# Two of the first four loads of an eight-core encoder kernel moved from SyncE's DMA queue to ScalarE's

## The chip, the cores and the metric

The kernel runs on all 8 cores of one Trainium2 chip, one program per core, each with its own data. The time is the device time of the slowest core in microseconds, taken over several runs; below also the "span", the time from the first to the last instruction of a core in one profiled execution.

## What is computed

One layer of a streaming encoder over a 1024-token prompt and 8 short running streams, all in float32. Cut to what matters here:

```
n = rmsnorm(x, g_mix)                       # x / sqrt(mean(x*x) + eps) * g_mix
g_a, g_b, g_c = sigmoid(n @ w_in[...])      # three gates
y_a = (s_b * causal_dwconv(s_c * s_h)) @ w_sc_out          # short convolution
y_b = group_norm(ssd_scan(...) * silu(z)) @ w_ssm_out      # Mamba-2 scan
y_c = silu(layernorm(causal_dwconv(c_a * sigmoid(c_g)))) @ w_cf_out
h = x + (g_a * y_a + g_b * y_b + g_c * y_c) @ w_o
h = h + (silu(u_a) * u_b) @ w_down          # u = causal_dwconv(rmsnorm(h) @ w_up)
h = h + (p @ w_ple_proj) * sigmoid(rmsnorm(h) @ w_ple_gate)
y = rmsnorm(h, g_final)
```

The first products of the kernel are columns of `n @ w_in`, so what they need is x, the gain g_mix, and the first columns of w_in.

## The kernel before

**Work and tiles.** Each core takes 128 of the prompt's tokens, one running stream, and the tokens before its window that the convolutions and the scan need. Features lie on the 128 partitions: x is `h_res`, 8 feature blocks (KD) of T = 176 columns each, 128x1408 in float32. Weights come as tiles of 128x1024 (512 KB, eight 128x128 blocks) from HBM, each used by eight matmuls that add into one PSUM bank. A ring of NR = 8 buffers `w_raw0` to `w_raw7` holds them; about 230 tiles are read in one order (UNITS, TILES). float32 matmuls stand twice in the trace, so the eight of a tile are 16 records.

**Who loads.** SyncE (SP) issues the weight tiles in order; from tile 8 on it waits before each issue until TensorE has finished the tile whose buffer is written again (`tile_mm`). Between tiles 6 and 20 it also issues 8 pieces of `xp`, the tokens of the prefix, 449 KB each. ScalarE (ACT) issues the gain columns of the table (`tab`, 4 KB) first and, after the second half of x has landed, the rest of the table (388.5 KB).

**How it begins.** SP's first four DMAs are: first half of x (352 KB, semaphore x_in0), first half of weight tile 0 (256 KB, w_first), second half of x (x_in1), second half of tile 0 (w_in0); then tile 1 and so on. Below, these four are called x0, w0a, x1 and w0b, and tile 1 is w1. TensorE does 12 matmuls on ones (L707, 24 records), then four matmuls of tile 0 on x0 and w0a (`gx` is x times the gain, made by VectorE), then four on the squares of x0 for the norm (L689, the function norm_w), then waits for w0b and does the other four of tile 0, then one more matmul for the norm (the schedule's step norm_w), then w1. The root of the norm is applied to the results of the first four tiles afterwards, so that these tiles need not wait for it.

**ScalarE at the start.** After the 4 KB load it loads the table of the root function (L911), waits for x_in0 and squares x0, waits for x_in1, issues the rest of the table, and squares x1. GpSimd copies columns of x once both halves are there, and the state columns once the table is.

The order of all later work is one list, SCHEDULE, that every engine follows. The change does not touch it.

Of the kernel before, what the change touches and what calls it, by code (L numbers as in the profile page):

```python
# [12 lines left out]
P = 128  # L13
# [3 lines left out]
KD = D // P  # L17
# [16 lines left out]
T = FAR + TS + NEAR + MAIN  # L34
# [289 lines left out]
def build(nc, A, O, scratch):  # L324
    with ExitStack() as ctx:
        sems = {}

        def S(name):
            if name not in sems:
                sems[name] = ctx.enter_context(nc.semaphore(name))  # L330
            return sems[name]
# [9 lines left out]
        def take(name, cols, dt=F32):  # L341
            where[name] = top[0]
            top[0] += -(-cols * 4 // 32) * 32
            return at(name, cols, where[name], dt)
# [3 lines left out]
        w_raw = [take(f"w_raw{s}", D) for s in range(NR)]  # L348
        w_lo = [at(f"w_lo{s}", D, w_at + s * D * 4, F32R) for s in range(NR)]
        tab, cst = take("tab", NTAB), take("cst", NCST)  # L350
        h_res, nf = take("h_res", KD * T), take("nf", KD * T)
# [91 lines left out]
        def chunk(t, k, w, lo=0, hi=None):  # L443
            return t[:, k * w + lo:k * w + (w if hi is None else hi)]
# [5 lines left out]
        def norm_cols(i):  # L450
            return M if i == 0 else MO

        def by_head(ap, n):
            return ap.rearrange("p (h n) -> p h n", h=n)
# [7 lines left out]
        def width(n):  # L462

            kind = UNITS[n][0]
            return T if kind in ("cfg", "cfa") else CW if kind == "C" else SX if kind in ("sc_c", "sc_h") else MO if kind in ("dn", "pp", "pg") else M
# [47 lines left out]
        def conv_width(ci):  # L513
            return CBW if ci < 4 else XH + W
# [40 lines left out]
        @block.sync  # L555
        def _(sp):
            def heads_of(hh, lo, hi):

                rows = scratch[0][:, lo:hi].rearrange("(j r) n -> r j n", r=2)[hh]
                return rows.unsqueeze(0).to_broadcast([64, XJ, hi - lo])  # L560

            half, wh = KD * T // 2, KD * P // 2
            for b in range(2):
                sp.dma_start(h_res[:, b * half:(b + 1) * half], A["xw"][:, b * half:(b + 1) * half]).then_inc(S(f"x_in{b}"), 16)
                sp.dma_start(w_raw[0][:, b * wh:(b + 1) * wh], A["w"][0, :, b * wh:(b + 1) * wh]).then_inc(S("w_in0" if b else "w_first"), 16)
            for q, (n, i, nk, k0) in enumerate(TILES):
                if q == 0:
                    continue
                if q >= NR:

                    sp.wait_ge(S("tile_mm"), q - NR + 1)
                sp.dma_start(w_raw[q % NR][:, 0:nk * P], A["w"][q, :, 0:nk * P]).then_inc(S(f"w_in{q % NR}"), 16)
                if 6 <= q < 6 + 2 * KD and q % 2 == 0:
                    b = (q - 6) // 2
                    sp.dma_start(chunk(xp, b, W, TS, TS + PX + PRE), A["xp"][:, b * (PX + PRE):(b + 1) * (PX + PRE)])\
                        .then_inc(S(f"xp_in{b}"), 16)
                if q == 15:
                    sp.dma_start(cst[:, 0:P], A["cst"][:, 0:P]).then_inc(S("ident_in"), 16)
                    sp.dma_start(dt_mask[:, :], A["dt_mask"]).then_inc(S("mask_in"), 16)
                if q == FIRST_TILE[U_POST + 18]:  # L580
                    sp.wait_ge(S("e_row"), 1)
                    sp.dma_start(scratch[0], e_row[0:HEADS, :]).then_inc(S("e_out"), 16)
                    sp.dma_start(scratch[1], c_row[0:HEADS, :]).then_inc(S("e_out"), 16)
                if q == FIRST_TILE[U_POST + 20]:
                    sp.wait_ge(S("e_out"), 2 * 16)
                    for hh in range(2):
                        sp.dma_start(by_head(e_small[64 * hh:64 * hh + 64, :], XJ), heads_of(hh, 0, SM)).then_inc(S("e0_in"), 16)
                for b in range(2):
                    if q == FIRST_TILE[U_POST + (30, 39)[b]]:

                        sp.wait_ge(S("hs_ps" if b else "xr_lo"), 1)
                        for g in (2 * b, 2 * b + 1):
                            rows = scratch[1][g * HG:(g + 1) * HG, :].rearrange("h n -> (h n)")
                            sp.dma_start(diff[g][:, :], rows.unsqueeze(0).to_broadcast([P, HG * P])).then_inc(S("sums_in"), 16)
                if q == FIRST_TILE[U_POST + 34]:
                    sp.wait_ge(S("m0_y"), 1)
                    sp.wait_ge(S("xr_hi"), 1)
                    for hh in range(2):
                        sp.dma_start(by_head(e_main[64 * hh:64 * hh + 64, :], XJ), heads_of(hh, SM, SM + P)).then_inc(S("e1_in"), 16)
                if q == FIRST_TILE[U_PRE + 1]:  # L600
                    sp.dma_start(cst[:, P:NCST], A["cst"][:, P:NCST]).then_inc(S("cst_in"), 16)
                if q == FIRST_TILE[UNIT["x", 0]]:
                    sp.dma_start(tab[:, TAB["g_ffn"]:NTAB], A["tab"][:, TAB["g_ffn"]:NTAB]).then_inc(S("tab_late"), 16)
                for b in range(4):
                    lo, hi = b * INNER // 4, (b + 1) * INNER // 4
                    if q == FIRST_TILE[U_POST + 40 + 3 * b]:
                        sp.wait_ge(S("hs_new"), 1)
                        sp.dma_start(O["ssm"][:, lo:hi], h_str[:, lo:hi]).then_inc(S("out_hs"), 16)
                    if q == FIRST_TILE[UNIT["ua", 1 + 3 * b]]:
                        sp.wait_ge(S("h_end"), 1)  # L610
                        sp.dma_start(O["ssm"][:, INNER + lo:INNER + hi], h_win[:, lo:hi]).then_inc(S("out_he"), 16)
            sp.wait_ge(S("st_ff"), 2 * FK)
            sp.wait_ge(S("st_sc"), 1)
            sp.wait_ge(S("st_cf"), 1)
            sp.wait_ge(S("st_xbc"), 24)
            sp.dma_start(O["st"][:, :], states[:, :]).then_inc(S("out_st"), 16)
            for piece in (0, 2):
                cols = slice(Y_PIECES[piece][0] * MO, Y_PIECES[piece][1] * MO)
                sp.wait_ge(S("y_done"), piece + 1)
                sp.dma_start(O["y"][:, cols], y_out[:, cols]).then_inc(S(f"out_y{piece}"), 16)  # L620
            for name in ("out_hs", "out_he"):
                sp.wait_ge(S(name), 4 * 16)
            for name in ("out_st", "out_y0", "out_y1", "out_y2"):
                sp.wait_ge(S(name), 16)
# [277 lines left out]
        def _(act):  # L902
# [3 lines left out]
            def load(dst, src, name):  # L906
                act.dma_start(dst, src).then_inc(S(name), 16)
# [5 lines left out]
            def root(out, src, idx, scale=1.0):  # L913
                act.wait_ge(S(ST_PS), idx + 1)
                A_(out, src, ACT.Sqrt, bias=eps[:, 0:1], scale=scale).then_inc(S(ST_OUT), 1)

            load(tab[:, 0:KD], A["tab"][:, 0:KD], "g_in")
            half = KD * T // 2
            act.wait_ge(S("consts"), 1)
            root_table()  # L920
            for b in range(2):
# [4 lines left out]
            for step in SCHEDULE:  # L926
# [44 lines left out]
                elif kind == "E" and evac_engine(arg[0]) == "act":  # L971
# [3 lines left out]
                    w = width(n)  # L975
# [66 lines left out]
                elif kind == "cE":  # L1042
# [3 lines left out]
                    pb, cv, w = pre[ci % 2], conv[ci % 2], conv_width(ci)  # L1046
# [117 lines left out]
                elif kind == "norm_h":  # L1164
                    i, = arg
                    w = norm_cols(i)
                    root(rstd[:, 0:w], PS[:, 5 + i, 0:w], STAT[f"norm_h{i}"])
                elif kind == "ff_tap":

                    half, m = arg  # L1170
# [702 lines left out]
```

## Time and profile before

| | us |
|---|---|
| median of 3 runs | 745.4 |
| the three runs | 745.35, 745.4, 829.42 |
| the profiled execution's own time | 744.82 |
| its span, slowest core (2; cores 4 and 7 show the same) | 743.0 |
| spans of the eight cores | 740.4 to 743.0 |
| TensorE busy in the span | 731.9 (99%) |
| VectorE, ScalarE, GpSimd busy | 427.1, 256.0, 160.7 |

The granted clock of TensorE is at its upper level (2.4 GHz; 0.997 to 0.999 in the cores' means) from the first slice to the last. Engines in the rows: PE is TensorE's matmul, PEld its weight load, SPq and ACTq the queue sides of SyncE and ScalarE, which issue DMAs. A row of the timeline has start, duration, engine, line, operation, output and inputs, count, and in brackets how long the engine stood idle before it and what ended that.

### The profile page before, as it was taken

The numbers are of one execution on the slowest core, as the hardware profiler recorded it, in microseconds if no ns is written. First come the engines' busy times: TensorE is split into PE (matmuls) and PEld (weight loads), VectorE is DVE, ScalarE is ACT, GpSimd is POOL, SyncE is SP. The second block draws the span as 40 slices with busy tenths as digits, with TensorE's granted clock in tenths as the row PEclk, the third lists the DMA queues.
The fourth block names the chain that finished last, engine by engine and source line by source line (L and its number), as shares of the span: only waits on it lengthen the run. The fifth ranks groups of instructions, "written<-read, shape, count | busy, mean of one in ns | idle before, by whom it ended". The sixth has DMA issues, their size and how long they took to land.

```text
span 743.0 us, 13648 instructions; the slowest of 8 cores (740.4 to 743.0 us)
## 1 busy us (share of the span) xinstructions
PE 731.9 (99%) x5455; PEld 722.6 (97%) x5455; DVE 427.1 (57%) x948; ACT 256.0 (34%) x457; POOL 160.7 (22%) x248
## 2 busy tenths in 40 slices
PE   9999999999999999999999999999999999999996
PEld 8999999999999999999999999999899999999996
DVE  4245963356978778778776303377712456653135
ACT  3233343365342233233324353156500333231032
POOL 1000100022533433433403014463000022220000
PEclk9999999999999999999999999999999999999999
DMA  8999982110020111111127576896676899899972
GB/s 242 327 313 320 266 288 64 29 58 30 30 57 29 29 58 29 29 58 30 30 82 232 171 210 239 242 337 228 207 249 225 233 327 316 270 256 249 282 203 111
DMA packets 42334, 129.75 MB, mean 175 GB/s; under 512 B 6624, under 2 KB 10528, under 8 KB 42144
## 3 DMA queue, kind: packets, MB, share of 16 engines
q1 hardware_dynamic: 41552, 127.07, 55.2%
q10 hardware_dynamic: 720, 1.82, 0.7%
q8 instruction: 43, 0.70, 0.4%
q14 instruction: 19, 0.16, 0.1%
HBM read 125.72 MB, written 3.15 MB: 173 GB/s over the span
## 4 chain that ended last, share of the span: by engine, by line
PE 90%; DVE 3%; DMA 3%; ACT 1%; issue 1%; SPq 0%; DVEq 0%; ACTq 0%
PE PS L683 51%; PE PS L650 29%; PE PS L775 3%; DMA w_raw<-in_w 3%; PE PS L766 2%; DVE conv L1347 1%; PE PS L700 1%; PE PS L870 1%; PE PS L867 1%; PE PS L809 0%; PE PS L853 0%; PE PS L852 0%; DVE yb_op L1685 0%; PE PS L844 0%; DVE rg L1682 0%
## 5 line engine op out<-in xcount | busy, mean ns | idle before, releaser
L683 PE MATMUL PS<-nf,w_raw 128*128 128x146 f32 (+3 forms) x1280 | 171.1, 293 | 0.7 <-DMA w_raw<-in_w 0.7
L683 PEld LDWEIGHTS PS<-nf,w_raw 128*128 128x128 f32 x1280 | 166.5, 190 | 1.9 <-issue 1.6
L650 PE MATMUL PS<-p_hi,w_hi 128*128 128x348 f32 x504 | 110.7, 328 | 0.0
L1200 POOL COPY pre<-tab 128x3 f32<-128x3 f32 x24 | 71.4, 2978 | 170.5 <-DVE conv L1347 124.9
L650 PE MATMUL PS<-p_hi,w_lo 128*128 128x348 f32 x480 | 102.7, 322 | 0.0
L650 PE MATMUL PS<-p_lo,w_hi 128*128 128x348 f32 x480 | 102.4, 321 | 0.0
L683 PE MATMUL PS<-gh,w_raw 128*128 128x146 f32 (+1 forms) x736 | 92.0, 287 | 0.0
L683 PEld LDWEIGHTS PS<-gh,w_raw 128*128 128x128 f32 x736 | 91.8, 189 | 0.0
L1347 DVE SCALAR_TENSOR_TENSOR conv<-pre,tab,conv 128x522 f32<-128x522 f32 (+1 forms) x132 | 86.9, 723 | 5.6 <-ACT conv L1066 4.6
L650 PEld LDWEIGHTS PS<-p_hi,w_hi 128*128 128x128 f32 x504 | 83.6, 188 | 0.1
L650 PEld LDWEIGHTS PS<-p_lo,w_hi 128*128 128x128 f32 x480 | 81.2, 188 | 0.0
L650 PEld LDWEIGHTS PS<-p_hi,w_lo 128*128 128x128 f32 x480 | 81.2, 188 | 0.0
L1347 DVE SCALAR_TENSOR_TENSOR v<-v_in,tab,v 128x176 f32<-128x176 f32 x240 | 76.4, 399 | 0.0
L1413 DVE TENSOR_TENSOR w_lo<-w_raw,w_hi 128x1024 fp32r<-128x1024 f32 x20 | 24.5, 1225 | 39.2 <-ACT w_hi L955 38.9
L1347 DVE SCALAR_TENSOR_TENSOR fa<-fb,tab,fa 128x146 f32<-128x146 f32 x88 | 32.7, 372 | 20.7 <-ACT fa L1176 19.2
L1068 ACT ACTIVATE pre<-PS 128x1044 f32<-128x1044 f32 x20 | 20.8, 1042 | 66.7 <-PE PS L650 66.7
L683 PE MATMUL PS<-u_op,w_raw 128*128 128x144 f32 x352 | 43.3, 286 | 0.0
L683 PEld LDWEIGHTS PS<-u_op,w_raw 128*128 128x128 f32 x352 | 43.2, 190 | 0.0
L1176 ACT ACTIVATE fa<-fb,tab 128x146 f32<-128x146 f32 x44 | 22.4, 509 | 60.0 <-DVE fb L1476 60.0
L683 PEld LDWEIGHTS PS<-yb_op,w_raw 128*128 128x128 f32 x256 | 32.0, 189 | 0.5 <-issue 0.5
L683 PE MATMUL PS<-yb_op,w_raw 128*128 128x146 f32 x256 | 32.1, 287 | 0.0
L1076 ACT ACTIVATE x_win<-conv 128x16 f32<-128x16 f32 x16 | 3.5, 217 | 82.4 <-DVE conv L1347 82.4
(287 smaller groups left out, 892.8 us busy)
## 6 DMA issues: line engine op xcount, KB each, us to landing
w_raw<-in_w SPq DMA_DIRECT2D x212, 512.0 KB, 5.7
xp<-in_xp SPq DMA_DIRECT2D x8, 449.0 KB, 15.7
w_raw<-in_w SPq DMA_DIRECT2D x8, 384.0 KB, 5.2
diff<-c_rows SPq DMA_DIRECT2D x4, 512.0 KB, 9.9
h_str<-in_hs ACTq DMA_DIRECT2D x1, 1024.0 KB, 7.9
e_main<-e_rows SPq DMA_DIRECT2D x2, 512.0 KB, 10.8
out_ssm<-h_str SPq DMA_DIRECT2D x4, 256.0 KB, 12.3
w_raw<-in_w SPq DMA_DIRECT2D x8, 128.0 KB, 2.7
```

The costliest lines, as they stand in the source:

```text
L650: last = pe.matmul(slot_p(n)[:, c, :], w, chunk(t, k, W, c * WC, (c + 1) * WC), start=k == 0 and z == 0, stop=k == KD - 1 and z == len(pai ...
L683: last = pe.matmul(slot(n), w_raw[q % NR][:, kk * P:(kk + 1) * P], operand(n, k), start=k == 0, stop=k == nk_all - 1)
L700: last = pe.matmul(PS[:, 4 + g, :], bt[0:rows, g * P:(g + 1) * P], xd[0:rows, g * 512:(g + 1) * 512], start=True, stop=True)
L766: last = pe.transpose(flat(6, 2)[:, i * P:(i + 1) * P], conv[n % 2][:, c0:c0 + P], ident)
L775: last = pe.matmul(PS[:, 7, 3 * P:4 * P], b_tok[:, (i * GROUPS + g) * P:(i * GROUPS + g + 1) * P], x_dec[:, i * P:(i + 1) * P], start=(i = ...
L867: pe.matmul(PS[64 * (r % 2):64 * (r % 2) + 64, 6, r // 2 * P:(r // 2 + 1) * P], xdt1[:, h * HD:(h + 1) * HD], lm[g % 2][:, r * P:(r + 1) * ...
L870: last = pe.matmul(PS[:, 7, jj * P:(jj + 1) * P], chunk(h_win, 4 * g + jj, P), chunk(c_win, g, M, SM), start=True, stop=True)
L1068: A_(thirds(pb[:, XH:w]), slot_p(n), ACT.Copy).then_inc(S("pre_in"), 1)
L1176: A_(fa[s][:, :], fb[s][:, FFK - 1:FFW], ACT.Identity, bias=tcol("ff_b", ch), scale=tcol("ff_w", ch * FFK + FFK - 1)).then_inc(S("ff_tap"), 1)
L1200: pool.tensor_copy(pre[ci % 2][:, 0:XH], tab[:, TAB["st_xbc"] + ch * XH:TAB["st_xbc"] + (ch + 1) * XH]).then_inc(S("pre_st"), 1)
L1347: return STT(out=out, in0=src, scalar=w, in1=out, op0=ALU.mult, op1=ALU.add)
L1413: TT(w_lo[q % NR][:, :], w_raw[q % NR][:, :], w_hi[i % NH][:, :].bitcast(F32), ALU.subtract).then_inc(S("w_lo"), 1)
```

## The change

The first half of x and the first half of tile 0 stay on SyncE's queue; the second halves go to ScalarE's queue, behind the 4 KB gain load and ahead of everything else that ScalarE does. Semaphores, buffers, sizes and waits are the same.

```diff
@@ sync
             half, wh = KD * T // 2, KD * P // 2
-            for b in range(2):
-                sp.dma_start(h_res[:, b * half:(b + 1) * half], A["xw"][:, b * half:(b + 1) * half]).then_inc(S(f"x_in{b}"), 16)
-                sp.dma_start(w_raw[0][:, b * wh:(b + 1) * wh], A["w"][0, :, b * wh:(b + 1) * wh]).then_inc(S("w_in0" if b else "w_first"), 16)
+            sp.dma_start(h_res[:, 0:half], A["xw"][:, 0:half]).then_inc(S("x_in0"), 16)
+            sp.dma_start(w_raw[0][:, 0:wh], A["w"][0, :, 0:wh]).then_inc(S("w_first"), 16)
@@ scalar
+            half, wh = KD * T // 2, KD * P // 2
             load(tab[:, 0:KD], A["tab"][:, 0:KD], "g_in")
-            half = KD * T // 2
+            load(h_res[:, half:2 * half], A["xw"][:, half:2 * half], "x_in1")
+            load(w_raw[0][:, wh:2 * wh], A["w"][0, :, wh:2 * wh], "w_in0")
             act.wait_ge(S("consts"), 1)
             root_table()
```

The start of SyncE's program before; `w_raw_49` is buffer 0 and `w_raw_50` buffer 1:

```order
1 L564 DMA h_res<-in_xw 128x704
2 L565 DMA w_raw_49<-in_w 128x512
3 L564 DMA h_res<-in_xw 128x704
4 L565 DMA w_raw_49<-in_w 128x512
5 L572 DMA w_raw_50<-in_w 128x1024
6 L572 DMA w_raw_51<-in_w 128x1024
```

And now:

```order
1 L563 DMA h_res<-in_xw 128x704
2 L564 DMA w_raw_49<-in_w 128x512
3 L571 DMA w_raw_50<-in_w 128x1024
4 L571 DMA w_raw_51<-in_w 128x1024
5 L571 DMA w_raw_52<-in_w 128x1024
6 L571 DMA w_raw_53<-in_w 128x1024
```

Tile 1 is now the third issue of this engine and not the fifth. The start of ScalarE's program before:

```order
1 L907 DMA tab<-in_tab 128x8
2 L911 ACT_TABLE_LOAD
3 L911 ACTIVATE unused<-eps 128x1
4 L925 ACTIVATE sq_w<-h_res 128x704
5 L907 DMA tab<-in_tab 128x777
6 L925 ACTIVATE sq_w<-h_res 128x704
```

And now:

```order
1 L906 DMA tab<-in_tab 128x8
2 L906 DMA h_res<-in_xw 128x704
3 L906 DMA w_raw_49<-in_w 128x512
4 L910 ACT_TABLE_LOAD
5 L910 ACTIVATE unused<-eps 128x1
6 L926 ACTIVATE sq_w<-h_res 128x704
```

Two DMAs stand ahead of the table load; the rest of the order is as it was.

## Rows read from the trace of the kernel before

**Rows 1.** Page, part 1: busy time, share of the span, instructions.

```profile
PE 731.9 (99%) x5455; PEld 722.6 (97%) x5455; DVE 427.1 (57%) x948; ACT 256.0 (34%) x457; POOL 160.7 (22%) x248
```

**Rows 2.** Spans and mean granted clock of cores.

```profile
core 2: 743.0 us, clock 0.999
...
core 7: 743.0 us, clock 0.999
```

**Rows 3.** Chain that ended last, core 2, first 70 us: start, duration, what.

```profile
2.59 8.88 DMA w_raw<-in_w
...
42.84 15.69 DMA w_raw<-in_w
...
58.67 4.24 PE PS L683 x32
```

**Rows 4.** TensorE's waits on core 2, whole span: us in total, times, longest.

```profile
PE PS L683 <- DMA w_raw<-in_w: 1.0, 2, 0.7
```

**Rows 5.** The chain on core 7, first 70 us.

```profile
2.58 10.31 DMA w_raw<-in_w
...
12.93 44.11 PE PS L683 x304
```

**Rows 6.** Timeline of core 2, first 20 us.

```profile
0.74 0.38 SPq L564 DMA_DIRECT2D h_res<-in_xw  x1
0.75 0.41 ACTq L907 DMA_DIRECT2D tab<-in_tab  x1
...
1.18 0.42 SPq L565 DMA_DIRECT2D w_raw<-in_w  x1
1.19 1.28 ACT L911 ACT_TABLE_LOAD   x1 [1.19 <-PEq L1843]
...
1.65 0.42 SPq L564 DMA_DIRECT2D h_res<-in_xw  x1
2.12 0.43 SPq L565 DMA_DIRECT2D w_raw<-in_w  x1
...
2.59 4.24 SPq L572 DMA_DIRECT2D w_raw<-in_w  x6
5.11 0.79 ACT L925 ACTIVATE sq_w<-h_res 128x704 f32<-128x704 f32 x1 [2.42 <-DMA h_res<-in_xw]
...
6.49 1.78 PE L683 MATMUL PS<-gx,w_raw 128*128 128x176 f32 x8
...
7.65 0.33 ACTq L907 DMA_DIRECT2D tab<-in_tab  x1
...
8.11 1.36 PE L689 MATMUL PS<-sq_w,ones 128*128 128x176 f32 x8
...
9.46 1.46 PE L683 MATMUL PS<-gx,w_raw 128*128 128x176 f32 x8
...
10.75 0.46 PE L689 MATMUL PS<-sq_w,ones 128*128 128x176 f32 x2
...
11.51 7.43 PE L683 MATMUL PS<-gx,w_raw 128*128 128x176 f32 x48 [0.30 <-DMA w_raw<-in_w]
```

**Rows 7.** Issue to landing of L564 (x0, x1), core 2.

```profile
DMA to landing us min/median/max: 4.3/5.2/6.0
```

**Rows 8.** Issue to landing of L565 (w0a, w0b), core 2.

```profile
DMA to landing us min/median/max: 4.6/5.9/7.3
```

**Rows 9.** DMA queues from 12 to 14 us, core 2; q1 is SyncE's, q10 ScalarE's.

```profile
q1 hardware_dynamic: 106, 0.39, 59.1%
q10 hardware_dynamic: 77, 0.24, 40.3%
```

**Rows 10.** DMA issues of core 2: line, engine, count, KB each, us to landing.

```profile
tab<-in_tab ACTq DMA_DIRECT2D x1, 388.5 KB, 8.7
```

**Rows 11.** Core 2 by stretch; last two columns are DMA share and GB/s.

```profile
2.00:3.00 1.00, 1.00 (x7) 1.00 (x6) 0.00 (x0) 0.67 (x2) 0.00 (x0) 1.00 0.69 113
3.00:4.00 1.00, 1.00 (x7) 1.00 (x6) 0.00 (x0) 0.00 (x0) 0.00 (x0) 1.00 0.86 301
```

## The prediction, made before the changed kernel was run

> **What bounds the kernel now.** I read the page first: TensorE is busy for 731.9 of 743.0 us [rows 1], so nothing but its own waits, some 11 us in all, can be gained, and 2% of the time (15 us, about what this measurement tells from no change) is out of reach for an edit of the first microseconds. Whatever delays TensorE there, though, is carried to the end, unless a later wait takes it up. The list of cores says which ones count: the spans go from 740.4 to 743.0, and cores 2 and 7 are at the top [rows 2].
>
> The chain of core 2 names the start: it runs over the DMA of w1, issued at 2.59 and landed 8.88 us later, at 11.47, to TensorE at 11.51, and then over one further DMA, a weight tile issued at 42.84 and landed at 58.53, where TensorE resumes at 58.67 [rows 3]. TensorE waits for weights twice, 1.0 us in all and 0.7 us the longer time [rows 4]; the other wait is the one at w1, so it came to that tile at about 57.95. On core 7 w1 lands later, at 12.89, and TensorE runs on from 12.93 without a second DMA in its chain [rows 5]. So core 7 passes any delay on in full, core 2 only what is over 0.7 us.
>
> The timeline gives TensorE's first steps on core 2 [rows 6]: tile 0's first half at 6.49, the norm's four matmuls at 8.11, the second half at 9.46, the last norm matmul at 10.75, done at 11.21, then 0.30 us of waiting for w1. The landings follow from issue and time to landing: x0 at 0.74 + 4.3 = 5.0 and x1 at 1.65 + 6.0 = 7.65 [rows 6, 7]; w0a at 1.18 + 4.6 = 5.8 and w0b at 2.12 + 7.3 = 9.4 [rows 6, 8]. The second half of tile 0 thus starts as w0b lands (9.4 against 9.46), just as the norm matmuls end (8.11 + 1.36 = 9.47): it is balanced to a tenth. w0a has 0.7 us of slack behind the warm-up matmuls.
>
> **The change, part by part.**
>
> *SyncE loses two issues.* They cost 1.65 to 2.59, 0.94 us with gaps [rows 6], so w1 is issued at 1.65. That is no 0.94 us of data: the six tile issues from 2.59 take 4.24 us, 0.71 each where the first four take 0.42 [rows 6], so the queue itself holds SyncE back, and the 16 engines' share is 0.69 from 2 to 3 us and 0.86 from 3 to 4, both below a full 1 [rows 11]. What can be filled at the start is what is idle in 2 to 4 us: 0.31 + 0.14 = 0.45 us. I take 0.3 us; bounds 0 and 0.45.
>
> *ScalarE gains two issues* of some 0.42 us, at about 1.2 and 1.65. The table load moves from 1.19 to about 2.1 and ends, with the small activation, at about 3.6; ScalarE stood idle for 2.42 us until x0 came and squared it at 5.11 [rows 6]. Cost nothing, hidden by the flight of x0; it would cost if x0 landed before 3.6. The rest of the table stays behind x_in1.
>
> *The order in which bytes come.* This is the term that counts. Before, one queue delivered x0, w0a, x1, w0b, w1 one after the other. Now x1 and w0b stand in a second queue, and beside them the first queue goes on to w1 and the tiles after it. How two queues share is seen where the big table load ran beside the weights: from 12 to 14 us, 77 packets of ScalarE's queue against 106 of SyncE's, 40.3% to 59.1% of the engines' time [rows 9]. 
>
> - w0a (128 packets) goes side by side with x1 (128 packets). Both are complete when both are moved, 960 KB from the start, which is when x1 landed before: 7.65. First matmul of tile 0 at about 7.7 instead of 6.49, +1.2 us. Four matmuls (6.49 to 8.11) and the norm's (8.11 to 9.47) take it to 7.7 + 1.62 + 1.36 = 10.7. Bounds: 5.8, as now (w0a is first in line), and 7.65.
> - w0b (128 packets) then goes side by side with w1 (128 packets): both are complete after 1728 KB, when w1 landed before, 11.47, less the 0.3 us above: 11.2. Bounds: 9.4 less 0.45, if it kept its place; and 11.5. I take 11.2, nearest to the row with near-equal turns [rows 9]. The second half of tile 0 begins at 11.2 instead of 9.46, so the +1.2 us at the first half disappears in this larger wait.
> - From the second half's start to the end of the last norm matmul it is 9.46 to 11.21, 1.75 us. w1 is there by then, so its wait of 0.30 us goes. TensorE begins w1 at 11.2 + 1.75 = 12.95 instead of 11.51: **+1.4 us** on core 2.
>
> The Trainium skill, in "DMA: Bandwidth & Descriptors", section "Queues, rings and completion order", has another rule for the sharing: an engine takes turns between queues by whole packets of some 9 to 17 descriptors, which would be about one transfer's share at a time. By it w0a would keep its place ahead of x1, and w0b would come whole, either just ahead of w1 (the sum becomes about -0.4) or just behind it (it stays at +1.4). The counts of packets between 12 and 14 us fit turns of either length [rows 9].
>
> *What follows.* On core 7 the same working gives: w1 landed at 12.89, so w0b now at about 12.6, plus 1.75 is 14.35, against 12.93 [rows 5]: +1.4 us, and nothing later takes it up. On core 2, TensorE comes to 57.95 + 1.4 = 59.35 at the tile that landed at 58.53 [rows 3]. That tile's landing does not move with its issue: it came 15.69 us after it, behind a full line of earlier ones, so core 2 goes on at 59.35 instead of 58.67, +0.7. The late start of tile 0 also lets SyncE issue tile 8 later, by the same 1.4 us; that line of some 15 us is its cover. Without it each weight wait would grow by that much. The table load, issued at 7.65 and landed 8.7 us later [rows 6, 10], feeds GpSimd and ScalarE, not TensorE's waits.
>
> Sum: 743.0 + 1.4 = 744.4 for core 7, the slowest; the profiled execution's own time is 744.82 for 743.0, so 746.2, and the median shown, 745.4, stands 0.6 above that execution. By the median it is 746.8. I put it at 746.5.
>
> **The rivals.**
>
> *The second halves keep their place, and the start is quicker (faster).* ScalarE's third issue and SyncE's third come at the same moment, about 1.65; if w0b is taken ahead of w1, or the second queue's packets start soon enough, w0b lands at 9.4 or a little before. Then the norm matmuls, ending at 9.47, set the second half, w1 comes up to 0.94 us earlier, core 2 loses its 0.30 us wait, core 7 up to 0.94 of its own. Core 2 is still held by the tile of 58.53, which gains at most what the engines idled at the start, 0.3 to 0.45. The slowest core gives -0.3 to -0.5 us: 745.0. It decides if w0b lands before 9.5. For it: 0.69 and 0.86 shares at the start [rows 11]. Against it: equal turns beside wider rows [rows 9]. The Trainium skill ("DMA: Bandwidth & Descriptors", "Issuing engines are not separate DMA queues") states that DMAs of several engines run on the same 16 and interleave, and that a second issuer saves only the issue time. This rival is that saving taken alone. Chance 0.27.
>
> *The second queue starts late (slower still).* The table load on this queue took 8.7 us to land for 388.5 KB [rows 10], though at 40% of a stream of 301 GB/s [rows 11] its bytes need 3.3 us: it stood in line behind what SyncE had issued. If x1 meets the same, it lands at 1.2 + 8.7 = 9.9 and w0b, with the 512 KB it shares turns with, 768 KB at 301 GB/s or 2.6 us later, at 12.5. Then w1 begins at 12.5 + 1.75 = 14.25, +2.7 us: 747.5 by the profiled execution, 748.1 by the median, 748.0 taken. Against it: at 1.2 us SyncE has only two or three transfers out, where the six tile issues of [rows 6] stood ahead of the table; and the 4 KB load issued beside x0 was no obstacle. Chance 0.13.
>
> **How the numbers follow.** The forecast (0.60) gives 746.5, with a range of its own of 745.5 (core 2's +0.7 on the slowest core, with the head start at its upper bound) to 747.5 (w0b behind w1 by one more turn). The range over the cases goes down to 744.5, the faster rival with all of its bounds, and up to 748.0, the slower one: it leaves out about 2 in 10, runs of these kernels differing by 0.6 us among the times shown. Every case lies within 15 us of the 745.4 before, so within 2%: 0.98; over 2% faster 0.005, slower 0.015 for what is unforeseen.
>
> **What would show it.** Right: in the timeline TensorE's second half of tile 0 (the second L683 group) starts at 10.5 to 12 us, behind a wait for the DMA of w_raw on core 2 and most others, and w1's matmuls start with no wait. The queue rows from 4 to 9 us show ScalarE's queue with 2816- and 2048-byte traffic beside SyncE's, and w0b's time from issue to landing is 9 us or more (now 7.3). The weight tile at 58.5 lands where it did, and core 2's second wait is gone. Wrong: w0b landing before 9.5, which would make the faster rival true; x1 landing after 9, the slower one; or a wait of TensorE for weights after 60 us, which would mean the line of tiles ran dry. The forecast hangs above all on the second queue not being served ahead of its equal turn.

## The result: slower by about 1.6 us

The ratio of the changed kernel to the kernel before is 1.0021, 95% interval 1.0013 to 1.0028: 1.6 us (1.0 to 2.1) on 745.4, where +1.1 was forecast by the median, in a range of 744.5 to 748.0. The lowest runs are 746.19 and 744.87. (The median of all 21 runs of the changed kernel, 748.1, still holds runs in which two or more cores got a lower clock throughout; the ratio leaves such runs out on both sides.) A change of less than 2% counts here as "the same"; a second measurement, beside the experiments below, gave 1.0017 (1.0008 to 1.0027).

The changed kernel's profiled execution took 747.96 us, its slowest core, now core 0, 746.1. That is 3.1 us above the profiled execution of the kernel before, twice what the ratio gives: it is one of the longer ones (the runs in the ratio go from 746.19 to 748.10). From the list of cores:

```profile
core 0: 746.1 us, clock 0.996
...
core 2: 743.1 us, clock 0.998
core 3: 745.6 us, clock 0.996
...
core 7: 744.6 us, clock 0.996
```

Three cores are late, and they are those with the lower mean clock; core 2 stands where it stood [rows 2].

**TensorE's first steps.** The timeline of core 2, TensorE alone:

```profile
8.33 1.46 PE L682 MATMUL PS<-gx,w_raw 128*128 128x176 f32 x8 [1.72 <-DMA w_raw<-in_w]
9.63 1.36 PE L688 MATMUL PS<-sq_w,ones 128*128 128x176 f32 x8
11.33 1.46 PE L682 MATMUL PS<-gx,w_raw 128*128 128x176 f32 x8 [0.34 <-DMA w_raw<-in_w]
12.63 0.46 PE L688 MATMUL PS<-sq_w,ones 128*128 128x176 f32 x2
12.93 1.36 PE L682 MATMUL PS<-gx,w_raw 128*128 128x176 f32 x8
```

Against [rows 6]: the first half of tile 0 at 8.33 (6.49 before), the second at 11.33 (9.46), w1 at 12.93 (11.51) and without a wait. On this core both halves of tile 0 now wait for weights. Issues and landings, from core 2's timeline and its landings by line:

```profile
0.74 0.41 ACTq L906 DMA_DIRECT2D tab<-in_tab  x1
1.19 0.45 ACTq L906 DMA_DIRECT2D h_res<-in_xw  x1
1.67 0.45 ACTq L906 DMA_DIRECT2D w_raw<-in_w  x1
2.15 1.28 ACT L910 ACT_TABLE_LOAD   x1 [2.15 <-issue]
3.45 0.20 ACT L910 ACTIVATE unused<-eps 128x1 f32<-128x1 f32 x1
4.43 0.79 ACT L926 ACTIVATE sq_w<-h_res 128x704 f32<-128x704 f32 x1 [0.78 <-DMA h_res<-in_xw]
...
DMA to landing us min/median/max: 7.1/7.1/7.1
...
DMA to landing us min/median/max: 3.8/7.5/9.6
```

The last two rows are issue to landing: SyncE's w0a (issued at 1.19, landed at 8.3; 4.6 us before [rows 8]) and ScalarE's line, whose longest, 9.6 us, is w0b: 1.67 + 9.6 = 11.3, where it was 9.4. The table load moved behind the two issues and still ended before x0 came. The queue rows of core 2, from 4 to 7 us and from 7 to 9, show why (packets, MB, share; as in [rows 9]):

```profile
q10 hardware_dynamic: 112, 0.29, 48.8%
q1 hardware_dynamic: 97, 0.20, 38.5%
...
q1 hardware_dynamic: 105, 0.40, 70.3%
q10 hardware_dynamic: 86, 0.17, 27.0%
```

**The clock.** The stretches of core 0 from 8 to 14 us (the third column from the right is the granted clock):

```profile
8.00:9.00 1.00, 0.16 (x1) 0.16 (x2) 0.00 (x0) 0.00 (x0) 0.00 (x0) 1.00 0.98 360
9.00:10.00 1.00, 1.00 (x6) 1.00 (x7) 0.91 (x3) 0.53 (x1) 0.80 (x2) 0.78 1.01 365
10.00:11.00 1.00, 1.00 (x6) 1.00 (x5) 1.00 (x3) 0.26 (x1) 0.58 (x1) 0.50 1.01 389
11.00:12.00 1.00, 1.00 (x5) 1.00 (x5) 0.67 (x2) 0.00 (x0) 0.00 (x0) 0.50 0.94 358
12.00:13.00 1.00, 1.00 (x5) 1.00 (x4) 0.00 (x0) 0.00 (x0) 0.00 (x0) 0.52 1.08 348
13.00:14.00 1.00, 1.00 (x8) 1.00 (x8) 0.00 (x0) 0.00 (x0) 0.00 (x0) 1.00 0.93 288
```

On this core w0a landed at 8.80, TensorE had stood idle for 2.35 us, and some 0.7 us after it resumed it was granted 0.50, the lower level (1.2 GHz), until 13. Its norm matmuls took 2.48 us for the 1.36 of core 2:

```profile
8.84 2.06 PE L682 MATMUL PS<-gx,w_raw 128*128 128x176 f32 x8 [2.35 <-DMA w_raw<-in_w]
10.69 2.48 PE L688 MATMUL PS<-sq_w,ones 128*128 128x176 f32 x8
13.01 1.36 PE L682 MATMUL PS<-gx,w_raw 128*128 128x176 f32 x8
```

So this core begins w1 at 14.50. Core 7 (idle 2.26 us) and core 3 (idle 2.02 us, between the halves) lost their clock too; core 4 did not after 2.25 us, nor core 2 after 1.72.

**A later wait.** At w1's start core 0 is 1.6 us behind core 2 (14.50 and 12.93); at the end it is 3.0 behind. Most of the rest is one wait for a weight tile near 492 us, which core 2 does not have. TensorE's waits of core 0 from 480 to 500 us:

```profile
PE PS L682 <- DMA w_raw<-in_w: 1.3, 1, 1.3
```

Core 3 waits 1.1 us there and core 7 0.6 us; the other cores do not. So the three cores that lost their clock are also the three that wait here, and the clock explains at most about half of core 0's delay.

### The profile page after: what moved, and what is told of

The parts are those of the page before. It is cut to its first block, busy times and chain, and to the rows that moved or that the text cites. A ratio compares the mean times of both kernels' runs of the same rounds, so it can differ in the third digit from the quotient of the medians.

```text
span 746.1 us, 13648 instructions; the slowest of 8 cores (742.7 to 746.1 us)
## 1 busy us (share of the span) xinstructions
PE 732.1 (98%) x5455; PEld 723.4 (97%) x5455; DVE 424.1 (57%) x948; ACT 255.8 (34%) x457; POOL 159.8 (21%) x248
## 3 DMA queue, kind: packets, MB, share of 16 engines
HBM read 125.72 MB, written 3.15 MB: 173 GB/s over the span
## 4 chain that ended last, share of the span: by engine, by line
PE 90%; DVE 4%; DMA 3%; ACT 1%; issue 1%; DVEq 0%; SPq 0%; ACTq 0%
PE PS L682 51%; PE PS L649 29%; PE PS L774 3%; DMA w_raw<-in_w 3%; PE PS L765 2%; DVE conv L1348 1%; PE PS L699 1%; PE PS L869 1%; PE PS L866 1%; PE PS L852 0%; PE PS L851 0%; PE PS L688 0%; DVE yb_op L1686 0%; PE PS L843 0%; DVE rg L1683 0%
```

## The experiments

All run on 8 cores in sets, each beside the kernel before on the same chip. One table holds what they share: landing times and the start of w1's matmuls, each the mean over the eight cores of one profiled execution, in us. The same means moved by up to 0.6 us between two executions of like loads (w1 lands at 11.08 in the kernel before and at 10.46 in e9, which issues the same DMAs), so only larger differences are read. "Ratio" is against the kernel before.

| kernel | w0a | x1 | w0b | w1 | w1 starts | ratio (95%) |
|---|---|---|---|---|---|---|
| before | 5.37 | 7.89 | 9.23 | 11.08 | 11.42 | |
| changed | 7.65 | 8.11 | 11.23 | 10.49 | 13.15 | 1.0021 (1.0013 to 1.0028) |
| changed, again | 7.57 | 7.96 | 11.44 | 10.51 | 13.45 | 1.0017 (1.0008 to 1.0027) |
| e1: x1 alone on ScalarE | 7.47 | 7.94 | 8.78 | 10.37 | 12.16 | 1.0011 (0.9998 to 1.0023) |
| e2: w0b alone on ScalarE | 6.69 | 8.84 | 7.11 | 10.56 | 11.93 | 0.9997 (0.9986 to 1.0008) |
| e3: changed, w1 held | 6.97 | 7.29 | 7.99 | 13.07 | 13.12 | 1.0056 (1.0043 to 1.0069) |
| e4: changed, idle filled | 7.49 | 7.87 | 10.83 | 10.17 | 12.75 | 1.0029 (1.0018 to 1.0041) |
| e5: tile 0 on ScalarE | 7.96 | 7.62 | 11.04 | 10.18 | 13.02 | 1.0027 (1.0016 to 1.0038) |
| e7: changed, w1 in halves | 7.63 | 7.93 | 10.56 | 10.99 | 13.26 | 1.0016 (1.0005 to 1.0027) |
| e8: e1, norm first | 7.36 | 7.85 | 8.75 | 10.43 | 10.96 | 0.9993 (0.9983 to 1.0002) |
| e8 again | 7.64 | 8.00 | 9.02 | 10.68 | 11.27 | 0.9996 (0.9987 to 1.0005) |
| e9: before, norm first | 5.24 | 7.57 | 8.91 | 10.46 | 10.94 | 0.9998 (0.9989 to 1.0007) |
| e10: e5, gain load moved | 6.16 | 9.13 | 7.25 | 10.72 | 12.23 | 1.0007 (0.9998 to 1.0015) |
| e11: e10, norm first | 6.01 | 9.08 | 7.31 | 10.69 | 12.17 | 1.0006 (0.9998 to 1.0015) |

The theory: **two queues take equal turns, packet for packet, so a transfer lands about when the transfer of the same rank (its place in its queue) does in the other.** The rival: ScalarE's queue is late as such.

**e1, x1 alone moved.** On SyncE's queue w0b follows w0a.

```diff
@@ after the change, sync
             sp.dma_start(w_raw[0][:, 0:wh], A["w"][0, :, 0:wh]).then_inc(S("w_first"), 16)
+            sp.dma_start(w_raw[0][:, wh:2 * wh], A["w"][0, :, wh:2 * wh]).then_inc(S("w_in0"), 16)
@@ scalar
-            load(w_raw[0][:, wh:2 * wh], A["w"][0, :, wh:2 * wh], "w_in0")
```

> Only the second half of x is on ScalarE's queue; SyncE issues x0, w0a, w0b, w1. Theory A (the two queues take equal turns, packet for packet, so a transfer is delayed by what stands at the same rank in the other queue): x1 (128 packets) runs beside w0a, so w0a lands with x1, at 7 to 8.8 us as in the changed kernel, and TensorE starts late; w0b then runs alone, ahead of w1, and lands at 9 to 9.5; the second half of tile 0 starts where the norm matmuls end, at 10 to 11.5; w1 begins at 12 to 13; the time is 0.3 to 1.2 us above the kernel before. Rival B (what costs is ScalarE's queue being late as such): w0a lands at 5 to 6 as before, x1 late, no loss for w0b; time as before within 0.3 us. Clock theory: where the idle time before the first matmul passes about 2 us, the granted clock is at 0.5 for the next few us on that core.

w0a landed at 7.47, beside x1, on SyncE's own queue: the delay falls on the queue that was not touched, which the rival does not allow. w0b came at 8.78. The time, 1.0011, is not clear of that of the kernel before. Three cores lost their clock again. On core 2 of e1:

```profile
7.99 2.10 PE L683 MATMUL PS<-gx,w_raw 128*128 128x176 f32 x8 [1.92 <-DMA w_raw<-in_w]
9.88 2.44 PE L689 MATMUL PS<-sq_w,ones 128*128 128x176 f32 x8
```

**e2, w0b alone moved** (SyncE: x0, w0a, x1, w1).

```diff
@@ after the change, sync
             sp.dma_start(w_raw[0][:, 0:wh], A["w"][0, :, 0:wh]).then_inc(S("w_first"), 16)
+            sp.dma_start(h_res[:, half:2 * half], A["xw"][:, half:2 * half]).then_inc(S("x_in1"), 16)
@@ scalar
-            load(h_res[:, half:2 * half], A["xw"][:, half:2 * half], "x_in1")
```

> Only the second half of tile 0 is on ScalarE's queue; SyncE issues x0, w0a, x1, w1. Theory A: w0b (128 packets) runs beside w0a (128 packets), both landing by about 7; x1 comes after them at 7.6 to 8.5; w0b is there long before the norm matmuls end, w1 comes at 11 to 11.5 as before or 0.3 sooner. TensorE starts at 6.5 to 7.3, the second half follows the norm without a wait, w1 begins at 11.2 to 11.8: time within 0.5 us of the kernel before. Rival B (ScalarE's queue is late as such, behind SyncE's): w0b lands at 11 or later, as in the changed kernel, and the time is 1 to 2 us above.

w0a and w0b land together, at 6.69 and 7.11, x1 pays (8.84), and the time is that of the kernel before. ScalarE's queue delivered w0b 2 us *earlier* than before: the rival is out.

**e5, tile 0 on ScalarE's queue, x on SyncE's.**

```diff
@@ after the change, sync
-            sp.dma_start(w_raw[0][:, 0:wh], A["w"][0, :, 0:wh]).then_inc(S("w_first"), 16)
+            sp.dma_start(h_res[:, half:2 * half], A["xw"][:, half:2 * half]).then_inc(S("x_in1"), 16)
@@ scalar
-            load(h_res[:, half:2 * half], A["xw"][:, half:2 * half], "x_in1")
+            load(w_raw[0][:, 0:wh], A["w"][0, :, 0:wh], "w_first")
```

> Both halves of x on SyncE's queue ahead of w1, both halves of tile 0 on ScalarE's. Theory A: x0 runs beside the gain load and w0a, x1 beside w0b; w1 has nothing beside it and stands behind them, so w0b and x1 land at about 9 to 9.4, w1 at 10.5 to 11.5; TensorE starts at 6.5 to 7, the second half at 9.5 to 10 (the last four gx come after x1), w1 begins at 11.3 to 12: within 0.6 us of the kernel before. Rival B (two queues cost as such): w0b at 11 or later and 1 to 2 us above.

Missed: w0b at 11.04 and w1, expected alone, before it at 10.18. I had left the 4 KB gain load out of the ranks. It is first in ScalarE's queue and has 128 rows like every other transfer, so w0a is second and goes with x1 (7.96 and 7.62), w0b third with w1. It is the changed kernel's pattern with the names exchanged.

**e10, the same with the gain load moved** behind x0 on SyncE's queue, to test that reading.

```diff
@@ after e5, sync: between x0 and x1
+            sp.dma_start(tab[:, 0:KD], A["tab"][:, 0:KD]).then_inc(S("g_in"), 16)
@@ scalar
-            load(tab[:, 0:KD], A["tab"][:, 0:KD], "g_in")
```

> As the kernel with both halves of tile 0 on ScalarE's queue (where w0a landed at 8.0 and w0b at 11.0 on the mean), but the 4 KB gain load goes to SyncE's queue behind x0, so that w0a and w0b are first and second in their queue and not second and third. Rank theory (a transfer shares turns with the transfer of the same place in the other queue, even where that is a 4 KB one): w0a lands with x0, at 4.5 to 5.5; w0b beside the gain load and part of x1, at 6 to 7.5; x1 at 7.9 to 9; w1 alone, at 10 to 10.7. TensorE starts at 6.2 to 6.6, the second half at 8.5 to 9.5, and w1 at 10.7 to 11.4: the time is 0 to 0.6 us below the kernel before. Rival (ScalarE's queue is late as such, whatever the rank): w0a at 7 or later, w0b at 10 or later, and the time 1 to 2 us above.

w0a lands at 6.16, with x0 (5.98 on the mean), and w0b at 7.25 instead of 11.04. Moving a load of 4 KB made one of 256 KB land 3.8 us sooner. The rank theory holds, though x0 itself, expected by 5.5, now shares its turns and came later. The start of w1 was expected at 10.7 to 11.4 and came at 12.23, and the time, expected up to 0.6 us below the kernel before, came out 0.5 above, not clear of zero. x1 lands last of the four, at 9.13, and the second half of tile 0 needs it; that this is what costs the time was not tested.

**e7, w1 in two halves** of 2048-byte rows, to tell turns by packets from shares by bytes. TensorE waits for both halves (that part is left out here).

```diff
@@ after the change, sync: for tile 1
+                if q == 1:
+                    sp.dma_start(w_raw[1][:, 0:wh], A["w"][1, :, 0:wh]).then_inc(S("w_1a"), 16)
+                    sp.dma_start(w_raw[1][:, wh:2 * wh], A["w"][1, :, wh:2 * wh]).then_inc(S("w_in1"), 16)
+                    continue
```

> As the changed kernel, but tile 1 is issued in two column halves, each 128 packets of 2048 bytes. If turns go packet for packet (theory A), w0b runs beside the first half of w1 alone and lands after 960 + 512 = 1472 KB instead of 1728 KB, some 0.7 us sooner than in the changed kernel (mean over the cores there 11.2 us): 10.3 to 10.7; the time is 0.4 to 0.8 us below the changed kernel's. If the queues share by bytes, w0b lands where it did, 11.0 to 11.4, and the time is the changed kernel's.

w0b landed at 10.56, within what was expected for turns by packets. That is 0.7 sooner than 11.23, hardly more than the 0.6 us by which such means move, so by itself this run is weak evidence; the packet counts from 7 to 9 us above show the same more directly. The time did not follow: two cores whose w0a was late lost their clock for longer and began w1 at 15.4 and 15.6.

**e3, w1 held back** until x1 has landed, so that w0b is alone.

```diff
@@ after the change, sync, ahead of tile 1
+            sp.wait_ge(S("x_in1"), 16)
```

> The changed kernel with one wait more: SyncE issues tile 1 only after the second half of x has landed, so nothing stands beside w0b. Theory A (w0b is late because of w1 beside it): w0b lands at 8.2 to 9.2, 2 us or more before its 11.2 in the changed kernel; w0a still lands beside x1, at 7 to 8; the second half of tile 0 starts where the norm matmuls end, 10 to 11; w1, issued at about 7.8, lands at 10.5 to 11.5 and starts at 11.8 to 12.8. The time is 0.3 to 1 us below the changed kernel, not below the kernel before, since the engines run out of work for about 0.5 us. Rival B (ScalarE's queue is late as such): w0b stays at 11.

w0b at 7.99, 3.2 us sooner: what SyncE issues beside it, w1 first, is what delays it. The time was misjudged by far. The DMA engines ran out of work after w1 was issued at 7.52 (on core 1 their share is 0.25 from 7 to 8 us and 0.00 from 8 to 9), and its landing took 6.99 us; from that core's chain and timeline:

```profile
7.52 6.99 DMA w_raw<-in_w
...
14.55 1.61 PE L683 MATMUL PS<-gx,w_raw 128*128 128x176 f32 x9 [3.20 <-DMA w_raw<-in_w]
```

TensorE stood idle for 3.20 us here, longer than on any core of the changed kernel, and kept its clock (third column from the right):

```profile
14.00:15.00 1.00, 0.45 (x3) 0.45 (x4) 0.00 (x0) 0.00 (x0) 0.28 (x1) 1.00 0.94 297
15.00:16.00 1.00, 1.00 (x8) 1.00 (x7) 0.00 (x0) 0.00 (x0) 0.25 (x2) 1.00 0.96 283
```

Cores 3 and 5 did the same after 3.19 and 3.15 us. Idle time alone thus does not decide whether the clock falls.

**e4, TensorE kept busy in its idle time.**

```diff
@@ after the change
-WARM = 12
+WARM = 16
                             norm_w(0)
+                            for _ in range(4):
+                                pe.matmul(PS[:, 7, 0:P], ones[:, :], ones[:, :], start=True, stop=True)
                             pe.wait_ge(S("w_in0"), 16)
```

> The changed kernel with TensorE kept busy where it stood idle: 16 instead of 12 warm-up matmuls, and 4 of the same on ones ahead of the wait for w0b. Clock theory (on the cores where TensorE stood idle for about 2 us it was granted 0.50 of the clock for some 3 us afterwards, 1 to 1.5 us lost): all cores are granted 1.00 up to 24 us, w1 starts within 0.3 us of 12.9 on all cores, none later than 13.3, the slowest core ends 0.8 to 1.5 us sooner and the time is 0.5 to 1.3 us below the changed kernel, but still above the kernel before by 0.3 to 1.2 us, the part that the DMA order costs. Without the clock theory: no change against the changed kernel, or slower by the added matmuls (up to 0.5 us).

In the profile the clock stayed at 1.00 in every stretch, and the slowest core ended at 743.5. (w1 began at 12.2 to 13.6 over the cores, a wider spread than expected.)

```profile
core 0: 743.5 us, clock 0.997
...
10.00:11.00 1.00, 1.00 (x9) 1.00 (x8) 1.00 (x3) 0.08 (x1) 0.39 (x1) 1.00 1.00 348
11.00:12.00 1.00, 1.00 (x11) 1.00 (x10) 0.49 (x2) 0.00 (x0) 0.00 (x0) 1.00 1.09 299
```

The time did not follow: 1.0029, no better than the changed kernel's. Part of that lies outside the spans. In the runs behind the ratios of all other kernels the time is 1.8 or 1.9 us above the longest span; in e4's it is 1.8 to 3.3 (746.78 for 743.5 in the profiled one). What this is stays open.

The spans alone tell more. On the mean of its runs, e4's slowest core is 1.15 us behind that of the kernel before in the same set; the changed kernel's, in its second measurement, is 1.4 us behind (745.2 and 743.8). No core of e4 has a mean clock below 0.997 in any of these runs. So most of the delay is there without the lost clock, as the landings have it. What the lost clock adds to the time is not separated: the difference of 0.3 us is within the scatter, and the added matmuls have a cost of their own.

**e8 and e9, the norm's matmuls ahead of tile 0,** with e1's DMA order and with the one before.

```diff
                     if q == 0:
+                        norm_w(0)
                         pe.wait_ge(S("w_first"), 16)
@@ between the halves
-                            norm_w(0)
```

> Only the second half of x on ScalarE's queue (SyncE: x0, w0a, w0b, w1), and TensorE does the four norm matmuls of x0 ahead of tile 0 and not between its halves. In the run of that split without this reordering w0a landed at 7.5 on the mean, w0b at 8.8, w1 at 10.4. So: norm matmuls from 6.4 to 7.7 in the shadow of w0a, first half of tile 0 from 7.6 to 9.2, the second at once, w1 from 10.8 to 11.1, against 11.4 in the kernel before; no idle of 2 us and so a granted clock of 1.00. The time is 0.2 to 0.8 us below the kernel before. Rival: the tile that lands at 58.5 holds the slowest core, and the time is within 0.2 us of the kernel before.

> The kernel before with that reordering of TensorE alone. The halves of tile 0 land as before (5.4 and 9.2 on the mean), so the second half starts at 9.3 as before and w1, which lands at 11.1 on the mean, sets the rest: w1 starts at 11.0 to 11.3, up to 0.3 us sooner. Time as before within 0.3 us. If the gain of the other kernel comes from the reordering and not from the queues, this one shows it too.

In e8 TensorE has the norm to do while w0a is late; core 2:

```profile
6.48 1.48 PE L689 MATMUL PS<-sq_w,ones 128*128 128x176 f32 x8
7.91 2.82 PE L683 MATMUL PS<-gx,w_raw 128*128 128x176 f32 x16
```

It begins w1 at 10.96 on the mean and is 0.5 and 0.3 us faster than the kernel before in two measurements, neither clear of zero. e9 shows the same start, 10.94, and no gain that can be told.

> Second measurement of the kernel with only x1 on ScalarE's queue and the norm matmuls of x0 ahead of tile 0, to see whether its gain (ratio 0.9993, 0.9983 to 1.0002) is clear of zero: 0.2 to 0.9 us below the kernel before.

> The same with the norm matmuls of x0 ahead of tile 0. Since w0a and x0 come early here, TensorE has nothing to wait for before 6.4 in either order; the norm first gives x1 1.3 us more: w1 starts at 10.6 to 11.2 and the time is 0 to 0.8 us below the kernel before, within 0.3 us of the kernel without the reordering.

e11 missed what was expected, w1 at 10.6 to 11.2 and a time at or below the kernel before: w1 began at 12.17, and the time is that of e10. The order of the norm makes no difference there.

> The changed kernel once more, to stand beside the others on one chip. As measured before: 1.3 to 2.1 us above the kernel before; w0a on the mean at 7.3 to 8, w0b at 11 to 11.5, w1 at 10.2 to 10.8; a granted clock of 0.5 for about 3 us on the cores where TensorE had stood idle longest.

As measured before.

## Why the prediction was right, and where it was not

*The number.* 746.5 was forecast, the ratio gives 747.0. The sum had come to 746.8; the 0.3 taken off it has no reason in the text. Its +1.4 us for the slowest core is also what the longest spans give on the mean of the second measurement, but in part by luck, since what makes a core the slowest was not in the sum. In 17 of the 20 runs behind the two ratios the slowest core is one with a mean clock of 0.996 or less; such cores (51 of 160) end at 744.8 on the mean, the others at 743.3.

*Two issues less on SyncE:* w1 went out at 1.66, landed at 10.49 on the mean (11.08 before); a gain of 0.3 was taken, 0.6 is at the edge of what one execution tells.

*Two issues more on ScalarE cost nothing:* the table load and its activation ended at 3.65, x0 was squared at 4.43.

*w0a beside x1, +1.2 us at the first matmul:* the step holds, the two land together (8.29 and 8.49 on core 2). The size missed: 7.65 was forecast from core 2's rows and called the upper bound, and core 2 got w0a at 8.29 and its first matmul at 8.33, +1.8 us. That the mean over the cores is 7.65 is chance; it was 5.37 before, and the cores spread from 6.2 to 8.9. The forecast took one number where the spread decides which cores lose most.

*w0b beside w1, 11.2:* measured 11.23. w1's start, 12.95 forecast for core 2, was 12.93, with two small errors that cancel: the second half began at 11.33 for 11.2, and took 1.60 us to w1 for 1.75. The five cores that kept their clock began w1 at 12.8 on the mean, 1.4 us after the 11.42 of all cores before. e3, e7 and e10 show the cause, e1 and e2 exclude that ScalarE's queue is slow in itself. I had weighed the Trainium skill's rule of whole packets in turn ("DMA: Bandwidth & Descriptors", "Queues, rings and completion order"), by which w0a would have kept its place ahead of x1. It did not: 7.65 against 5.37, with 97 packets of SyncE's queue beside 112 of ScalarE's. The measurement decides: the turns here are shorter than a transfer, and near equal in the profile's packets.

*The faster rival* is refuted: the saving (w1 out 0.93 us earlier, 1.66 for 2.59) is there, but w0b did not keep its place, and that cost more. By the Trainium skill's statement ("DMA: Bandwidth & Descriptors", "Issuing engines are not separate DMA queues") that a second issuer saves only the issue time, taken alone, the time would have been 745.0; that transfers interleave, which it states too, is what the landings show.

*The slower rival* is refuted too: x1 landed at 8.11 on the mean and not at 9.9, w0b at 11.23 and not at 12.5.

*What came after, the missed steps:* the sum assumed the granted clock at its upper level throughout. On 3 of 8 cores it fell to 0.50 for some 3.4 us, at 1.1 us for the norm matmuls alone (2.48 for 1.36), and core 0 came to w1 at 14.50. The sum also let nothing happen after 60 us; a wait for weights there was one of its signs of being wrong. Core 0 has one, 1.3 us at 492. With both it ended at 746.1, where the forecast for the slowest core was 744.4. The argument by core 7 was weak as well: its w1 at 12.89 was one execution's, and in the changed kernel core 7 had it at 10.76. In the 87 runs of the kernel before that the other ratios rest on, each of the eight cores is the slowest in 6 to 17.

*Core 2's wait at 58.5 taken up:* its second wait for weights is gone, as forecast, but the size missed. TensorE began that tile at 58.77, 0.1 us later than before, where +0.7 was forecast: the tile landed at 57.79 and not at 58.53, and of the 1.4 us only 1.0 was left shortly before it. A wait of 0.3 for VectorE's sum of squares follows (63.21 for 62.89 at the transposes), and the span is the one before, 743.1 for 743.0.

*Not settled:* where the waits for weights at 492 us come from. No core of the kernel before has one in its profile; in the changed kernel's second profile three cores do, up to 1.6 us, one of which had kept its clock; e2 has four of 0.2 to 0.6 us and is no slower. They may belong to a late core or to the scatter of landings.

## What to carry to other kernels

Splitting the first loads over two queues does not only start them sooner, it reorders their landings: count the rank of every transfer in its queue, tiny ones too, and look at what stands at the same rank in the other queue and how wide its rows are. Here one queue already delivered in the order of need, and every split brought some transfer forward at the cost of another; none of them is faster than the kernel before by more than the noise. If TensorE must wait at the start, give it useful work first (here the norm), since a wait of 2 us may cost its clock as well.

## What the runs showed of the hardware

Two queues shared the engines by short turns, near equal in packets whatever their width (112 to 97 from 4 to 7 us, 86 to 105 from 7 to 9, where the bytes stood at 0.17 to 0.40 MB). A 4 KB load of 128 rows counted as a full rank (e5 against e10, w0b at 11.04 and 7.25).

TensorE's clock: over all profiled executions here, 22 idle times of 1.87 to 3.20 us came before a stretch of matmuls near the start, and 18 of them went with a fall to 0.50. It began between 1.0 us before TensorE resumed and 1.4 us after, and lasted some 3.4 us (6.8 on two cores of e7). The four without a fall are the changed kernel's core 4 (2.25 us) and cores 1, 3 and 5 of e3 (3.15 to 3.20). None of the idle times of 1.5 to 1.8 us had one.

With the DMA engines out of work, a 512 KB tile took 4.2 to 7.1 us to land in e3: at 11.0 to 12.1 us on cores 0, 2, 4 and 6, at 14.4 to 15.0 on 1, 3, 5 and 7, a pattern not expected and not explained.
